# Five edits around the sparse-attention stage of a one-layer decoder kernel

## The diff under test

- GpSimd makes the low parts of four more units before it waits for the row list, and VectorE takes one of them (unit 6 of pair 14), ahead of its first row.
- The 16 bias products of the sample rows stand in four groups behind the units of one half pair, instead of together behind it.
- The new key and value rows, spread over 128 partitions, are read back from the outputs in memory by four transfers each; the four products with a selection matrix, and the matrix, are gone.
- The bias table of the prompt is made by one product for all eight heads and written by one transfer.
- The convolution of the sample columns of all eight channel tiles is five operations in pair 30; the prompt columns go two tiles at a time. Semaphores are merged.

```diff
-    return p < 2 or KP < p < VP and j in (2, 6) or VP <= p < VP + 8 and j % 2 == 1
+    return p < 2 or u == 8 * KP + 6 or KP < p < VP and j in (2, 6) or VP <= p < VP + 8 and j % 2 == 1
...
-            def tabs2(h):
-                ...
-                for e in range(2):
-                    r = slice(NB * e, NB * e + NB)
-                    pe.matmul(bank(6 + e, 0, TW), rb[r, h + e:h + e + 1].to_broadcast([NB, P]), const("onehot")[r, :],
-                              start=True, stop=True).then_inc(S["tab_done"], 1)
+            def bias_table():
+                pe.wait_ge(S["rb_in"], 16)
+                pe.matmul(bank(6, 0, TW, H), rb[:], const("onehot")[0:NB, :], start=True, stop=True).then_inc(S["tab_done"], 1)
...
-            for p in range(4, 8):
-                win_half(p, 0)
-                win_half(p, 1)
-                tabs2(2 * (p - 4))
+            pairs(4, 5)
+            bias_table()
+            pairs(5, 8)
...
-            win_half(KP + 1, 1)
-            ...
-            for g in range(NPG):
-                m = pe.matmul(bank(5, 4 * H * g, 4 * H), onebT[:, g * P:g * P + P], rbk[:], start=True, stop=True)
-            m.then_inc(S["bias_done"], 1)
+            def bias_at(j):
+                if j == 0:
+                    ...
+                for g in range(*((0, 3), (3, 8), (8, 13), (13, 16))[j]):
+                    m = pe.matmul(bank(5, 4 * H * g, 4 * H), onebT[:, g * P:g * P + P], rbk[:], start=True, stop=True)
+                if j == 3:
+                    m.then_inc(S["bias_done"], 1)
+
+            win_half(KP + 1, 1, bias_at)
...
-                elif n < 16:
-                    src, half = kn if n < 14 else vn, n % 2
-                    pe.wait_ge(S["nat_copied"], 10 if n < 14 else 12)
-                    m = pe.matmul(out, const("rnew", NS), src[:, 512 * half:512 * half + 512], start=True, stop=True)
...
-                copy(table[:, h % 2, :], bank(6 + h % 2, 0, TW)).then_inc(S["tab_copied"], 1)
-                act.dma_start(scratch[h].rearrange("(p w) -> p w", w=TW + 1)[:, 0:TW], table[:, h % 2, :]).then_inc(tabs[h % 2], 16)
+                copy(table, bank(6, 0, TW, H)).then_inc(S["tab_copied"], 1)
+                act.dma_start(scratch.rearrange("h (p w) -> h p w", w=TW + 1)[:, :, 0:TW],
+                              table.unsqueeze(1).to_broadcast([H, P, TW])).then_inc(S["tab_out"], 16)
...
+                if p in (KP + 4, KP + 5):
+                    name, rows = ("k_sample", knrep) if p == KP + 4 else ("v_sample", vnrep)
+                    ...
+                    for t in range(DT):
+                        act.dma_start(rows[t:P:DT, :], O[name].rearrange("(b t) w -> t b w", t=DT)[t].unsqueeze(1).to_broadcast([DB, DT, AW])
+                                      ).then_inc(S["kn_in" if p == KP + 4 else "vn_in"], 16)
...
             turn = 20
+            lows(UNIT * KP + 7)
             for n in range(UNITS):
                 dve.wait_ge(ks[n % RK], 16 * (n // RK + 1))
...
-                    dve.wait_ge(S["nat_copied"], 14)
+                    dve.wait_ge(S["kn_in"], 16 * DT)
                     weigh(knrep[:], qstep_k[:])
...
+            def conv_samples():
+
+                x = cx[:, :, SEQ:TOK].rearrange("p i (b t) -> p i b t", b=DB)
+                part = view(scw, 0, [CT, DB, DT])
+                for j in range(3):
+                    w = gcol[:, 3 * KT + CT * j:3 * KT + CT * j + CT].unsqueeze(2).unsqueeze(3).to_broadcast([P, CT, DB, DT])
+                    step(dve.tensor_tensor(part if j else x, us[:, :, :, j:j + DT], w, ALU.mult))
+                    if j:
+                        step(dve.tensor_tensor(x, x, part, ALU.add))
...
-                        step(dve.tensor_scalar(ps_, us[:, i, :, 0:DT], tap, None, ALU.mult))
...
-                        step(dve.scalar_tensor_tensor(out=ps_, in0=us[:, i, :, j:j + DT], scalar=tap, in1=ps_, op0=ALU.mult, op1=ALU.add))
...
+                        if c == UNIT - 2:
+                            conv_samples()
...
-            lows(UNIT * KP)
+            lows(UNIT * KP + 4)
             pool.wait_ge(S["rows_ready"], 1)
             pool.wait_ge(S["q_wide"], 2)
             for n in range(UNITS + RK):
-                lows(UNIT * KP + n if n < RK else unit_end(n - RK) + 4)
+                lows(UNIT * KP + 4 + n if n < RK else unit_end(n - RK) + 4)
                 gather(n)
```

More of the change, by code:

```diff
@@ L56 @@
 SEGS = [QI0, Q0, K0, V0, CX0, CC0, CB0]
-CONST_P = [("ident", P), ("rs", 4 * P), ("rall", P), ("rnew", P), ("s32", NS), ("b4", P), ("ok4", 4),
+CONST_P = [("ident", P), ("rs", 4 * P), ("rall", P), ("s32", NS), ("b4", P), ("ok4", 4),
            ("iota", NPG), ("tpos", 1), ("nd", DT), ("lo", NB), ("npos", DT), ("par", 1)]
@@ L178, in build @@
         qstep = sb("qstep", [P, 8])
-        rb = sb("rb", [2 * NB, H])
+        rb = sb("rb", [NB, H])
         rbs = sb("rbs", [NB, H])
@@ L251, in build @@
         stN, uN = zf[0:2 * DB, 0:AW], zf[0:18, AW:2 * AW]
-        table = view(uv, 0, [2, TW])
+        table = view(uv, 0, [TW], H)
         rl, rln = view(uv, 0, [2, 2, 512]), uv[0:ID, 2048:2048 + NS]
@@ L276, in build @@
             "kiwi_done kiwi_copied  kin_copied kept_out amat_ready wc_turned wc_copied "
-            "tab_done tab_copied bias_in consts_set early_free "
+            "tab_done tab_copied tab_out kn_in vn_in bias_in consts_set early_free "
             "win_evac chunk_used vl_pool vl_dve ptf_ready ptw_read newpos_read rbk_ready qn_turned qn_copied q_wide rows_ready oneb_ready oneb_turned oneb_copied "
@@ L282, in build @@
             "plog_done plog_read pmax_ready pexp_done pprob_ready pt_turned pt_copied po_done po_copied "
-            "unit_read conv_done tmax_ready tmax_turned tmax_wide tmax_back lg_shifted lg_exp lsum_ready lsum_wide "
+            "unit_read conv_done soft_ready soft_turned lg_shifted lg_exp "
             "sp_ready unit_summed o_copied ot_done ot_copied "
@@ L291, in build @@
         xt_in = [ctx.enter_context(nc.semaphore(f"xt_in{i}")) for i in range(len(XT_PIECES))]
-        tabs = [ctx.enter_context(nc.semaphore(f"table_out{i}")) for i in range(2)]
         scratch = nc.dram_tensor("bias_scratch", [H, P * (TW + 1)], F32, kind="Internal").ap()
@@ L353, in _ @@
             eng.dma_start(cp[:, P:], I["const_p"][:, P:]).then_inc(S["consts_in"], 16)
-            for e in range(2):
-                eng.dma_start(rb[NB * e:NB * e + NB, :], I["rel_bias"]).then_inc(S["rb_in"], 16)
+            eng.dma_start(rb[:], I["rel_bias"]).then_inc(S["rb_in"], 16)
             eng.dma_start(rbs[1:NB, :], I["rel_bias"][0:NB - 1, :]).then_inc(S["small_in"], 16)
@@ L662, in _ @@
             pe.wait_ge(S["qn_copied"], 2)
-            pe.wait_ge(S["tab_copied"], H)
+            pe.wait_ge(S["tab_copied"], 1)
             for half in range(2):
@@ L694, in _ @@
             oneb_turn(3)
-            win_half(KP + 1, 1)
[L696 to L701, removed]
-            for g in range(NPG):
-                m = pe.matmul(bank(5, 4 * H * g, 4 * H), onebT[:, g * P:g * P + P], rbk[:], start=True, stop=True)
-            m.then_inc(S["bias_done"], 1)
+            def bias_at(j):
+                if j == 0:
+                    pe.wait_ge(S["oneb_copied"], 4)
+                    pe.wait_ge(S["rbk_ready"], 4)
+                    for s in range(4):
+                        m = pe.matmul(bank(4, 0, 1), const("rs", NS)[:, s * P:s * P + P], comb[:, UNITS, s:s + 1],
+                                      start=(s == 0), stop=(s == 3))
+                    m.then_inc(S["spread_done"], 1)
+                for g in range(*((0, 3), (3, 8), (8, 13), (13, 16))[j]):
[3 more added lines that the diff above has]
+            win_half(KP + 1, 1, bias_at)
             def turn_rows(n):
@@ L735, in after @@
                     n = 4 * (p - KP - 2) + 2 * half + j // 2
-                    if j % 2 and n < 17:
+                    if j % 2 and n < 13:
                         turn_rows(n)
@@ L747, in _ @@
             pe.wait_ge(S["ul_ready"], 1)
-            pe.wait_ge(S["nat_copied"], 17)
+            pe.wait_ge(S["nat_copied"], 13)
             for half in range(2):
@@ L781, in tops @@
                     pe.wait_ge(S["ul_copied"], 2)
-                    pe.wait_ge(S["tmax_ready"], 1)
-                    transpose(bank(4, 0, P, H), small[:, 0:H]).then_inc(S["tmax_turned"], 1)
+                    pe.wait_ge(S["soft_ready"], 1)
+                    transpose(bank(4, 0, P, H), small[:, 0:H]).then_inc(S["soft_turned"], 1)
             def sums(j):
                 if j == 0:
-                    pe.wait_ge(S["tmax_wide"], 1)
-                    transpose(bank(7, 0, H), smx).then_inc(S["tmax_back"], 1)
+                    pe.wait_ge(S["soft_ready"], 2)
+                    transpose(bank(7, 0, H), smx).then_inc(S["soft_turned"], 1)
                 elif j == 3:
-                    pe.wait_ge(S["lsum_ready"], 1)
```

(76 more changed lines are left out.)

## The computation

```python
score = einsum('bths,bth->bts', relu(qi . ki) * 64**-0.5, wi * 16**-0.5)   # indexer
_, idx = lax.top_k(score, 256)                       # rows each sample token attends to
ks = where(idx < past, cache_k[phys, off], k_new[nidx])
vs = where(idx < past, cache_v[phys, off], v_new[nidx])
logits = q . ks * 128**-0.5 + rel_bias[rel_bucket(q_pos - idx)]
out = softmax(logits) . vs
...
u = cc * cx
y = sum(conv_w[j] * full[:, j:j + T] for j in range(3))   # full = 2 state rows, then u
c = (cb * y) @ w_pb
```

## Where the time went without the edit

| what | value |
|---|---|
| time, median of 3 runs | 1773.06 us (1772.83 to 1774.95) |
| the profiled execution: time, span | 1776.01 us, 1774.2 us |
| TensorE busy | 1735.7 us, 98% |
| VectorE, ScalarE, GpSimd busy | 59%, 39%, 30% |
| VectorE busy, 400 to 450 us | 49.41 of 50 us; DMA share 0.95, 333 GB/s |
| TensorE waits for GpSimd's `VL`, 250 to 300 us | 6.1 us in 6 waits |
| TensorE waits for VectorE's `sp`, 500 to 550 us | 4.1 us in 4 waits |
| VectorE waits for ScalarE's `VH`, 250 to 480 us | 22.9 us in 12 waits |
| table products (L550), 8 of them | 3.7 us busy |
| row products (L726), 4 of them | 4.4 us busy |

### One profiled run, no edit

The page is one execution under the profiler, slowest core; times in us unless marked ns, Lnnn a source line. Parts: engine busy times, 40 slices in busy tenths (PEclk is TensorE's granted clock), DMA queues, the critical chain, the costliest instruction groups (busy, mean ns, idle before and its releaser), DMA issues.

```text
span 1774.2 us, 32403 instructions
## 1 busy us (share of the span) xinstructions
PE 1735.7 (98%) x13634; PEld 1689.2 (95%) x13634; DVE 1052.0 (59%) x1193; ACT 688.1 (39%) x848; POOL 538.2 (30%) x432
## 2 busy tenths in 40 slices
PE   9899989999999999999999999999999999999997
PEld 9769989999988999999999999999999999999996
DVE  5979988799997432355446544455444554455543
ACT  5534433544444555333333333333333333233332
POOL 1627777889866668200231000000000000000001
PEclk9999999999999999999999999999999999999999
DMA  8616557989979965544454444444444444444442
GB/s 312 204 48 181 178 175 268 338 304 330 315 269 314 328 240 156 219 166 165 167 189 155 161 163 164 164 166 166 166 166 166 166 166 165 161 162 161 160 164 101
DMA packets 74512, 350.87 MB, mean 198 GB/s; under 512 B 9058, under 2 KB 11234, under 8 KB 53380
## 3 DMA queue, kind: packets, MB, share of 16 engines
q1 hardware_dynamic: 50304, 269.32, 44.7%
q0 software_dynamic: 19584, 71.31, 11.4%
q10 hardware_dynamic: 4516, 8.71, 1.3%
HBM read 342.86 MB, written 6.44 MB: 197 GB/s over the span
## 4 chain that ended last, share of the span: by engine, by line
PE 80%; DVE 16%; POOL 1%; issue 1%; DMA 1%; ACT 0%; POOLq 0%; ACTq 0%; DVEq 0%
PE PM L448 19%; PE PM L450 19%; PE PM L449 19%; PE PM L428 6%; PE PM L430 6%; PE PM L429 6%; DVE ix L1391 2%; DVE scw L1393 2%; DVE scw L1390 2%; PE PM L410 1%; PE PM L799 1%; DVE VL L1215 1%; DVE lg L1450 1%; DVE kv L1449 1%; DVE mask L1323 1%
## 5 line engine op out<-in xcount | busy, mean ns | idle before, releaser
L865 ACT ACTIVATE WH<-wring 128x2048 fp32r<-128x2048 f32 (+1 forms) x163 | 307.3, 1885 | 679.9 <-PE PM L450 676.1
L1601 DVE TENSOR_TENSOR WL<-wring,WH 128x2048 fp32r<-128x2048 f32 x159 | 364.6, 2293 | 341.0 <-ACT WH L865 340.9
L1732 POOL TENSOR_TENSOR VL<-wring,VH 128x512 fp32r<-128x512 f32 x274 | 358.1, 1316 | 180.3 <-ACT VH L865 175.7
L428 PE MATMUL PM<-hH,VH 128*128 128x288 f32 x1312 | 398.8, 304 | 10.0 <-POOL VL L1732 6.5
L429 PE MATMUL PM<-hL,VH 128*128 128x288 f32 x1312 | 389.1, 297 | 0.0
L430 PE MATMUL PM<-hH,VL 128*128 128x288 f32 x1312 | 387.8, 296 | 0.0
L448 PE MATMUL PM<-XH,WH 128*128 128x288 f32 x1280 | 379.1, 296 | 1.5 <-DVE WL L1608 1.5
L448 PE MATMUL PM<-YH,WH 128*128 128x288 f32 x1280 | 379.4, 296 | 0.0
L449 PE MATMUL PM<-YL,WH 128*128 128x288 f32 x1280 | 377.6, 295 | 0.0
L449 PE MATMUL PM<-XL,WH 128*128 128x288 f32 x1280 | 377.6, 295 | 0.0
L450 PE MATMUL PM<-XH,WL 128*128 128x288 f32 x1280 | 376.3, 294 | 0.0
(11 more groups left out here) (280 smaller groups left out, 1703.1 us busy)
## 6 DMA issues: line engine op xcount, KB each, us to landing
wring<-w_in SPq DMA_DIRECT2D x176, 512.0 KB
wring<-w_mlp_in SPq DMA_DIRECT2D x64, 1024.0 KB
wring<-w_mlp_out SPq DMA_DIRECT2D x64, 1024.0 KB
wring<-w_o SPq DMA_DIRECT2D x16, 1024.0 KB
wring<-w_pb SPq DMA_DIRECT2D x8, 1024.0 KB
wring<-w_pa SPq DMA_DIRECT2D x8, 1024.0 KB
xT<-x_t SPq DMA_DIRECT2D x1, 2304.0 KB, 10.0
kv<-x_prompt SPq DMA_DIRECT2D x2, 1024.0 KB, 8.6
```

What stands on the lines that cost most here:

```text
L428: pe.matmul(out, vh, th[:, k, :], start=(k == 0), stop=False)
L865: return act.activation(out, in_, ACT.Copy, **kw)
L1601: dve.tensor_tensor(WL[:, i % 2], wring[:, i % 2], WH[:, i % 2], ALU.subtract).then_inc(S["wl_ready"], 1)
L1732: pool.tensor_tensor(VL[:, u % 4], r, VH[:, u % 4], ALU.subtract).then_inc(S["vl_pool"], 1)
```

## A guess before measuring

TensorE, busy for 98% of the span, was taken to set the time, with VectorE nearly as full in between. Terms 1.5 + 2 + 5 + 1.5 - 2 = 8 us gave 1765.0 us, range 1760.0 to 1770.0.

## On the chip

Change in run time: -0.23%.

| what | before | after |
|---|---|---|
| time, median (20 runs each, side by side) | 1775.61 us | 1770.41 us |
| ratio, 95% interval | | 0.9977 (0.9970 to 0.9983) |
| the profiled execution: span | 1774.2 us | 1767.8 us |
| TensorE busy | 1735.7 us | 1726.9 us |
| table products / row products | 8 / 4 | 1 / 0 |

The account below looks back on a forecast made before the run.

Parts of the forecast that it names:

- The row list comes at 252.2 us whatever TensorE does: Ahead of the row list: seven of eight table products go, about 3.2 us, but VectorE finishes the list at 252.2 us regardless.
- Four low parts ahead, with the one-hot pieces next: At 250 to 300 us: most of TensorE's 6.1 us waiting goes, but transposes need one-hot pieces; 1.5 us kept with table products.
- Bias products between weight products keep the clock: At the sample rows' bias products: spreading them avoids the clock's fall to 0.62 and 0.52; about 2 us gained.
- Row products gone: At the new key and value rows: four products go, 4 x 1.25 = 5 us; VectorE, having waited 22.9 us in all, can follow.
- 2 us set aside for where it is full: From 386 to 432 us, VectorE saturated and DMA at 0.95: earlier TensorE and 1 MB of read-back should cost 2 us.
- Convolution: Where VectorE is full: 24 small steps dropped, five added; of 4.1 us of waits for it, 1.5 us counted back.

## Afterwards

### Why the prediction missed

The five edits gained 5.2 us (1775.61 to 1770.41 us) where 8 us were forecast. The forecast time also started from 1773.06 us, 2.55 us less than the kernel before took in the runs beside the changed one. The main cause of the shortfall is the single write of the bias table. Its 1.5 MB leave from eight partitions, 195 ns for a packet instead of 59. ScalarE waits up to 8.8 us for weights, TensorE then waits 5.7 us near 150 us (in pair 6 of the 44 pairs of weight units) and then runs at half its clock (0.50 granted), and everything behind is late. With the table made and written as before and all else changed, the kernel took 1766.64 us, 0.9951 of the time before; with the whole change 1770.41 us, 0.9977. The table's edit alone made the kernel before slower, 1.0024.

Below, "early" and "late" say when ScalarE starts to round the same unit of weights, against the kernel before, in one profiled execution of each.

**The row list comes at 252.2 us whatever TensorE does.** This is the step that failed first and cost most. It priced the table's edit as a saving of 3.2 us that is swallowed ahead of the list. The list hangs on a product that TensorE makes behind unit 108. Before, this product was done 0.8 us ahead of VectorE's first use of it. With TensorE late VectorE waited 4.11 us for it, and the last step of the list began at 256.31 us instead of 252.20 us. Of these 4.1 us, 2.8 are the later first use and 1.3 are small steps of VectorE that grew while GpSimd made the low parts ahead (one from 0.23 to 1.21 us). With the table's edit alone the step began at 255.54 us. The step also counted products and not the transfer: before, eight writes read 128 partitions each, 4.3 us to landing; the new write reads eight.

**Four low parts ahead, with the one-hot pieces next: 1.5 us kept of these and the table products.** The mechanism was right, the size too low. The changed kernel is 3.5 us late going into the list, 3.9 us early behind the low parts and level after a wait of 3.2 us for the last one-hot piece: 3.5 us remain. With the table as before it goes from 1.5 us early to 8.9 and then to 4.1, a gain of 2.6 us. The low parts took away the stop at the list and made a shorter one behind it. The low part ahead of VectorE's first row took 2.45 us in the changed kernel, not 0.7.

**Bias products between weight products keep the clock: 2 us.** This came as forecast: the granted clock stayed at 1.00 where it had been 0.62 and 0.52, and 2.4 us were gained from the last one-hot piece to behind the products. This is read from the traces; no run took this part alone.

**Row products gone: 5 us, and VectorE can follow; 2 us set aside for where it is full.** This step missed too. By pair 23, 4 us had been gained (from 2.4 to 6.4), and 2.7 us of them went again ahead of pair 24, where TensorE waited for a low part that GpSimd made late. GpSimd had waited 3.2 us for VectorE to free a row buffer. With the products put back in place of the read-back the time was 0.9978 of before against 0.9977, so the read-back's net worth was nothing that can be measured, where 3 us were forecast. The mis-sized thing is the slack: VectorE's waits of before were counted, but not that its subtractions grow from 0.69 to 1.7 us and more where GpSimd's run beside them. With the read-back issued from the weights' queue and not by ScalarE, TensorE's waits in that stretch were 1.3 us instead of 3.5.

The Trainium skill (SBUF — State Buffer, section Who interferes with whom) has a VectorE instruction with two SBUF inputs contend with a GpSimd instruction that reads SBUF. The subtractions are of this kind, and the traces agree: those of 1.7 to 2.5 us each overlap a subtraction of GpSimd, those of 0.69 us with the products put back do not; no run here took GpSimd's part away to isolate it.

**Convolution: 1.5 us.** Too low: from before it to behind it the changed kernel's lead grew from 3.6 to 6.8 us. The stop and the dip of the clock to 0.70 at 545 us before are gone from the trace. No run took this part alone.

So two terms of the sum failed. The table cost about 4 us net (0.9977 against 0.9951, spans 3.5 us apart) instead of nothing, and the row products brought nothing measurable instead of 3 us. The convolution and the low parts gave 1.7 and 2.0 us more in the traces than was counted, and this luck hid part of the miss.

### What to carry to other kernels

Before merging products or transfers, look at what the next consumer reads: a product that leaves its result on eight partitions instead of 128 can move the cost to the transfer behind it, and here the weight loads paid. Repeating a small source across all partitions by TensorE, 3.7 us for eight heads here, was the cheap way to write it many times. When time is said to be swallowed by a later wait, check what that wait itself hangs on.

### What the runs showed of the hardware

- In this kernel packets of 1.5 KB took on average 59 ns from 128 partitions, 195 ns from eight, 613 ns from one. Eight writes from one partition each, spread over four pairs, were slower (1778.70 us) than one write from eight partitions (1770.41 us).
- Here the transfer with the slow source took from the others more than its bytes: while the table moved 0.45 MB in 8 us, the weights' queue moved 0.52 MB; with the table at 0.19 MB from all partitions it moved 1.12 MB.
- The Trainium skill (DMA: Bandwidth & Descriptors, section Rules for kernel authors) confines a transfer whose outermost size is 8 to at most eight of the 16 engines. The single write has eight heads outermost and took 45.0% of 16 engines, under that half; the one-head writes have 128 outermost and took 74.2%. This agrees, though no trace here names the engine. Whether the few partitions or the few engines made the single write slow is not told apart here; the one-head writes show that a single partition is enough to be slow.
- ScalarE's queue needed 0.6 us to issue one read-back transfer and 0.33 us for one table write of before.
